# Output projection of the second layer: from fp32 products to three fp32r products on split weights and split attention outputs

## The edit

The eight tiles of the layer's output projection become kind p: they are split by ScalarE and VectorE. yT_odd goes; the transposed outputs are written as a high part into hT_hi (ScalarE) and a low part into hT_lo (VectorE, from the same PSUM bank). orow moves from the arena to xn, since w_lo is now in use at that time. row_project_odd takes the place of row_project in this layer: three products for each earlier one, all of a tile's products for one t before the next t. ScalarE's list gets the high parts of tiles 0 and 1 between the warm-up root and take_o(5), and those of tiles 2 to 7 behind the six copies. VectorE's list gets the low part of tile 0 ahead of the last sums of squares; behind the six scalings the six low parts of the outputs with the low part of tile 1 after the third; then those of tiles 2 to 7.

```
--- before.py
+++ after.py
@@ -96,7 +96,7 @@
         if name == "peer":
             kinds += ["u"] * NJ + ["v"] * NJ
         else:
-            kinds += ["p" if name in ("mix_in", "query") else "d"] * n
+            kinds += ["p" if name in ("mix_in", "query") or (name, layer) == ("mix_out", 1) else "d"] * n
     seen, out = {k: 0 for k in "dpuv"}, []
     for k in kinds:
         out.append((k, seen[k]))
@@ -241,8 +241,7 @@
         vrow = area(6144, NT, D)
         ckT = area(9216, 8, P)
         cv = area(10240, D)
-        orow = area(11264, NT, D)
-        yT_odd = area(1024, DC, T)
+        orow = xn
         pe_ = area(17408, 2, 2, T)
         pT = area(18944, 2, NT, P)
         krow = area(19712, D)
@@ -383,6 +382,7 @@
         on_root = sem("on_root")
         on_ready = sem("on_ready")
         oT_ready = sem("oT_ready")
+        y_odd_high = sem("y_odd_high")
         y_odd_ready = sem("y_odd_ready")
         keys_in = sem("keys_in")
         fin_in = sem("fin_in")
@@ -423,8 +423,8 @@
         def xT_pair_at(c):
             return ps[:, 2 + c // 2, 256 * (c % 2):256 * (c % 2) + 256]
 
-        def mix_y(layer):
-            return proj[:, YT_EVEN:YT_EVEN + DC, :] if layer == 0 else yT_odd
+        def mix_y():
+            return proj[:, YT_EVEN:YT_EVEN + DC, :]
 
         block = ctx.enter_context(nc.Block())
 
@@ -637,11 +637,9 @@
                         mm.then_inc(multiplied, 1)
                         beside(nb * 4 + q)
 
-            def row_project(g0, act, order, beside=None, before=None):
+            def row_project(g0, act, order, beside=None):
 
                 for n, (nb, q) in enumerate(order):
-                    if before:
-                        before(n)
                     g = g0 + n
                     pe.wait_ge(landed[g % RING], 16 * (g // RING + 1))
                     w = ring[:, g % RING, :].rearrange("p (c n) -> p c n", c=2)
@@ -656,6 +654,23 @@
                     mm.then_inc(multiplied, 1)
                     if beside:
                         beside(n)
+
+            def row_project_odd(g0):
+
+                for n, (nb, q) in enumerate(MIX_OUT1):
+                    if n in (0, 2):
+                        pe.wait_ge(y_odd_ready, 3 + 3 * (n // 2))
+                    hi, lo = (y.rearrange("p (c n) -> p c n", c=2) for y in split_landed(g0, n))
+                    for t in range(NT):
+                        ts = slice(t * P, (t + 1) * P)
+                        for cc in range(2):
+                            c = 2 * q + cc
+                            for m, (l_, r_) in enumerate(((hT_hi, hi), (hT_hi, lo), (hT_lo, hi))):
+                                mm = pe.matmul(ps[:, 3 * nb + t, :], l_[:, c, ts], r_[:, cc, :],
+                                               start=(c == 0 and m == 0), stop=(c == DC - 1 and m == 2))
+                        if q == 3 and t < NT - 1:
+                            mm.then_inc(rows_done, 1)
+                    mm.then_inc(multiplied, 1)
 
             def gate_rows(n, rows=range(4)):
 
@@ -1063,11 +1078,6 @@
                         mm = pe.transpose(ps[:, b, c * P:(c + 1) * P], orow[:, t, (4 * hf + c) * P:(4 * hf + c + 1) * P], ident)
                     mm.then_inc(oT_ready, 1)
 
-            def y_odd_in(n):
-
-                if n in (0, 2):
-                    pe.wait_ge(y_odd_ready, 3 + 3 * (n // 2))
-
             def peer(layer):
                 at = stage_tiles(layer)["peer"]
 
@@ -1173,13 +1183,13 @@
                 if layer == 0:
                     project(0, at["mix_in"], 26, 0, beside=rwkv_prep)
                     rwkv_units()
-                    row_project(at["mix_out"], mix_y(0), MIX_OUT0, beside=last_norm)
+                    row_project(at["mix_out"], mix_y(), MIX_OUT0, beside=last_norm)
                 else:
                     project(2, at["mix_in"], 16, 42, rotated=16)
                     pe.wait_ge(proj_taken, 42 + 16)
                     row_project_hT(at["mix_in"] + 16, beside_v)
                     attention()
-                    row_project(at["mix_out"], mix_y(1), MIX_OUT1, before=y_odd_in)
+                    row_project_odd(at["mix_out"])
                 norm_T(2 * layer + 1)
                 project(2 * layer + 1, at["query"], 16, proj_base(layer))
                 gate_rows(2 * layer + 1)
@@ -1418,15 +1428,20 @@
                         exps(n + 2)
                     if n >= 5 and n % 4 == 1:
                         take_o(n // 4 - 1)
+                mo = stage_tiles(1)["mix_out"]
                 act.activation(root_warm, ft("eps", 0), ACT.Sqrt)
+                for n in range(2):
+                    high(mo + n)
                 take_o(5)
                 act.wait_ge(on_sums, 1)
                 act.activation(odiv, oss, ACT.Sqrt).then_inc(on_root, 1)
                 for b in range(6):
                     hf, t = b // 3, b % 3
                     act.wait_ge(oT_ready, b + 1)
-                    act.activation(yT_odd[:, 4 * hf:4 * hf + 4, t * P:(t + 1) * P], ps[:, b, :].rearrange("p (c m) -> p c m", c=4),
-                                   ACT.Copy, scale=lamc[:, 3:4]).then_inc(y_odd_ready, 1)
+                    act.activation(hT_hi[:, 4 * hf:4 * hf + 4, t * P:(t + 1) * P], ps[:, b, :].rearrange("p (c m) -> p c m", c=4),
+                                   ACT.Copy, scale=lamc[:, 3:4]).then_inc(y_odd_high, 1)
+                for n in range(2, 8):
+                    high(mo + n)
 
             def peer(layer):
                 at = stage_tiles(layer)["peer"]
@@ -2059,7 +2074,9 @@
                         lowest(n + 2)
                     if n >= 6 and n % 4 == 2:
                         square_sums(n // 4 - 1)
+                mo = stage_tiles(1)["mix_out"]
                 chained(dve.scalar_tensor_tensor(odiv, sum_p[:, 0, :], NORM_EPS, sum_p[:, 0, :], ALU.mult, ALU.mult))
+                low(mo)
                 chained(square_sums(5))
                 dve.scalar_tensor_tensor(oss, oss, 1.0 / P, odiv, ALU.mult, ALU.add).then_inc(on_sums, 1)
                 dve.wait_ge(on_root, 1)
@@ -2069,6 +2086,16 @@
                     o3 = orow[:, t, 512 * hf:512 * hf + 512].rearrange("p (h e) -> p h e", h=4)
                     n0 = HEADS.index((t, 4 * hf))
                     tt(o3, o3, bc(odiv[:, n0:n0 + 4], 2, P), ALU.mult).then_inc(on_ready, 1)
+                for b in range(6):
+                    hf, t = b // 3, b % 3
+                    if b == 3:
+                        low(mo + 1)
+                    yT = [a[:, 4 * hf:4 * hf + 4, t * P:(t + 1) * P] for a in (hT_hi, hT_lo)]
+                    dve.wait_ge(y_odd_high, b + 1)
+                    dve.scalar_tensor_tensor(yT[1], ps[:, b, :].rearrange("p (c m) -> p c m", c=4), lamc[:, 3:4], yT[0].bitcast(F32),
+                                             ALU.mult, ALU.subtract).then_inc(y_odd_ready, 1)
+                for n in range(2, 8):
+                    low(mo + n)
 
             def rank(layer, t, lows):
```

18 lines of the change are left out of this document (8 added, 10 removed).

## The computation

```
o = softmax-difference attention, 8 heads of 128 columns     # (tokens, 8, 128)
o = rmsnorm(o, subln) * (1.0 - lam_init)
y = o.reshape(tokens, 1024) @ w_out_odd                      # 1024 x 1024
x = x + gate * y
h = rmsnorm(x, norm_ffn) * (1 + scale) + shift               # then the PEER mixer
```

## Baseline

| | us |
|---|---|
| median of 3 runs | 3228.75 |
| lowest, highest | 3225.45, 3230.9 |
| profiled execution, its own time | 3223.86 |
| its span | 3222.0 |

### Its profile

The page is one execution under the profiler, slowest core; times in us unless marked ns, Lnnn a source line. Parts: engine busy times, 40 slices in busy tenths (PEclk is TensorE's granted clock), DMA queues, the critical chain, the costliest instruction groups (busy, mean ns, idle before and its releaser), DMA issues.

```text
span 3222.0 us, 53166 instructions
## 1 busy us (share of the span) xinstructions
PE 3117.9 (97%) x20890; PEld 2735.9 (85%) x20890; DVE 2004.2 (62%) x4274; ACT 1157.8 (36%) x1592; POOL 11.2 (0%) x23
## 2 busy tenths in 40 slices
PE   7999989999999999999999979999999999999998
PEld 4967768999999998888887966999999998888887
DVE  3864544587878636566656564487878735666566
ACT  4521103354444532222223353345454532222222
POOL 0000000000000000000000000000000000000000
PEclk9999989999999999999999989999999999999999
DMA  6345503456565766666673303356565675666763
GB/s 233 110 160 179 199 24 141 128 183 214 183 210 178 253 200 217 203 224 224 206 238 127 118 14 131 117 174 221 166 228 170 227 253 176 224 225 205 238 206 132
DMA packets 280795, 585.05 MB, mean 182 GB/s; under 512 B 17616, under 2 KB 181584, under 8 KB 274208
## 3 DMA queue, kind: packets, MB, share of 16 engines
q1 hardware_dynamic: 139808, 424.38, 39.1%
q10 hardware_dynamic: 139008, 151.00, 14.2%
q0 software_dynamic: 1792, 7.01, 0.6%
HBM read 478.77 MB, written 103.55 MB: 181 GB/s over the span
## 4 chain that ended last, share of the span: by engine, by line
PE 90%; DVE 7%; DMA 1%; ACT 1%; issue 1%; SPq 0%; DVEq 0%; ACTq 0%
PE ps L1135 33%; PE ps L574 13%; PE ps L576 13%; PE ps L575 13%; PE ps L1111 4%; DVE arena L1544 3%; PE ps L652 3%; DMA ring<-in_ada 1%; PE ps L547 1%; PE ps L635 1%; PE ps L785 1%; PE ps L762 1%; PE ps L774 1%; DVE w_lo L1544 1%; PE ps L721 1%; PE ps L1084 1%
## 5 line engine op out<-in xcount | busy, mean ns | idle before, releaser
L1544 DVE TENSOR_TENSOR w_lo<-ring,w_hi 128x1024 fp32r<-128x1024 f32 x568 | 692.0, 1220 | 341.6 <-ACT w_hi L1204 340.9
L574 PE MATMUL ps<-hT_hi,w_hi 128*128 128x384 f32 x2576 | 872.5, 339 | 0.0
L575 PE MATMUL ps<-hT_lo,w_hi 128*128 128x384 f32 x2576 | 860.8, 334 | 0.0
L576 PE MATMUL ps<-hT_hi,w_lo 128*128 128x384 f32 x2384 | 797.1, 334 | 0.0
L1204 ACT ACTIVATE w_hi<-ring 128x1024 fp32r<-128x1024 f32 x370 | 391.7, 1060 | 982.0 <-PE ps L576 783.5
L1135 PE MATMUL ps<-w_lo,ga_hi 128*128 128x512 f32 x1512 | 596.6, 395 | 0.0
L1135 PE MATMUL ps<-w_hi,ga_lo 128*128 128x512 f32 x1512 | 596.5, 395 | 0.0
L1135 PE MATMUL ps<-w_hi,ga_hi 128*128 128x512 f32 x1512 | 596.5, 395 | 0.0
L1544 DVE TENSOR_TENSOR arena<-arena 128x512 bf16<-128x512 bf16 (+7 forms) x943 | 429.2, 514 | 104.2 <-PE ps L1111 94.5
L1492 ACT ACTIVATE w_hi<-ring 128x1024 fp32r<-128x1024 f32 x224 | 238.2, 1064 | 697.8 <-PE ps L1135 655.9
L574 PEld LDWEIGHTS ps<-hT_hi,w_hi 128*128 128x128 f32 x2576 | 483.6, 188 | 2.9 <-issue 2.5
(11 more groups left out here) (299 smaller groups left out, 2225.3 us busy)
## 6 DMA issues: line engine op xcount, KB each, us to landing
ring<-in_u SPq DMA_DIRECT2D x256, 512.0 KB, 3.7
ring<-in_v SPq DMA_DIRECT2D x256, 512.0 KB, 3.3
ring<-in_ada SPq DMA_DIRECT2D x96, 512.0 KB, 4.5
act_dram<-arena SPq DMA_DIRECT2D x256, 192.0 KB, 3.9
g_dram<-arena ACTq DMA_DIRECT2D x48, 1024.0 KB, 4.2
arena<-g_dram ACTq DMA_DIRECT2D x32, 1536.0 KB, 9.4
arena<-act_dram ACTq DMA_DIRECT2D x32, 1536.0 KB, 14.7
ring<-in_mix_in SPq DMA_DIRECT2D x42, 512.0 KB, 3.2
```

Source lines behind the costliest of these rows:

```text
L574: pe.matmul(out, hi[:, c, :], hT_hi[:, c, :], start=(c == 0), stop=False)
L575: pe.matmul(out, hi[:, c, :], hT_lo[:, c, :], start=False, stop=False)
L576: mm = pe.matmul(out, lo[:, c, :], hT_hi[:, c, :], start=False, stop=(c == DC - 1))
L1544: return dve.tensor_tensor(out, a, b, op)
```

## Expected

TensorE, busy 97% of the span, was taken to bound the kernel. Terms of -8.4, +2.0, +0.2, 0 and +0.15 us, plus 0.15 for the clock, gave -5.9 us: 3222.9 us from 3228.75, range 3217.5 to 3227.

## On the chip

Change in run time: -0.28%.

The changed kernel has a median of 3224.21 us over 12 runs (3218.59 to 3227.44); the kernel before, timed in the same session, 3230.25 us. The ratio is 0.9972, with a 95% interval of 0.9959 to 0.9985: about 9 us less, between 5 and 13. The two medians lie only 6.0 us apart. Three of the twelve executions of the kernel before took 3241 to 3246 us and none of the changed kernel took over 3227.44, and these three pull the ratio down; nothing shows that their extra time lies in the changed stage. The time lies in the forecast range. The ratio is past the 0.2% that I had called hard to tell from none, but its interval reaches to both sides of it; a second set of 12 runs gave 0.9986 (0.9972 to 0.9999), about 4.5 us, with the medians 4.0 us apart. The profiled execution took 3227.39 us, span 3225.5 us. That is 3.5 us longer than the profiled span of before, though the kernel is faster.

What follows compares the result with a forecast made beforehand.

Steps and rivals of the forecast that it cites:

- Term 1: Output projection on TensorE: 144 records at 0.2267 us take 33.0 us in place of 41.4, so -8.4 us.
- R2: Rival: weight loads set the projection's pace, 27.1 us for the products, -11.4 us in all (3217.4); chance 0.04.
- Term 2: ScalarE's two high parts ahead of the last attention output's copy delay that copy and what follows: +2.0 us.
- Term 3: Transposed outputs written in two parts, by ScalarE and VectorE, ahead of the projection: +0.2 us, bounds 0 and 0.5.
- Term 4: The other weight tiles' splits are covered, 0 us; a 3 us cover at the query projection's second half.
- Term 5: Projection's tail: VectorE's residuals late at the hand-over as row blocks come 1.36 us apart, +0.15 us, bounds 0 and 0.4.
- The sum: All terms together -6.05 us, plus 0.15 for the clock: -5.9 us, 3222.9 us at the median.
- R1: Rival: TensorE's clock rises too late at the projection's start, +1.6 us, result about -4.3 us (3224.5); chance 0.15.
- R4: Rival: no effect, the saved time returns in the query projection, whose tiles 0 and 1 are split later; chance 0.04.

Runs made afterwards that it cites:

- again_before: The kernel before, unaltered, profiled a second time: 51.44 us from the root's table load to the reciprocal behind the projection (51.73 in the first profile).
- two_products: Changed kernel with the third product (hT_lo, hi) left out of the projection, output not the reference's: 34.84 us from table load to reciprocal, against 44.88.
- highs_early: Changed kernel with the high parts of tiles 0 and 1 two steps earlier in ScalarE's list: 42.99 us from table load to reciprocal; 0.9972 of before.
- four_highs: Changed kernel with four high parts in place of two ahead of take_o(5): 46.80 us from table load to reciprocal, against 44.88.
- before_warm: Kernel before plus filler, 26 transposes of a constant by TensorE ahead of the last scaling: 49.99 us from table load to reciprocal; 0.9987 of before.
- highs_early_warm: highs_early plus the filler of before_warm, order of the projection unchanged: 43.02 us from table load to reciprocal; 0.9961 of before.
- lows_doubled: Changed kernel with the low parts of tiles 2 to 6 computed twice, once into unused memory: 44.89 us from table load to reciprocal, against 44.88.
- interleaved: highs_early with tile 0's products begun after three transposed blocks, the other three transposed behind tile 0: 43.23 us from table load to reciprocal.
- interleaved_warm: interleaved plus 26 filler transposes of a constant by TensorE: 41.64 us from table load to reciprocal; 0.9977 of before.

## Looking back

### Why the prediction was right, and where it was not

**Term 1** said 33.0 us for 144 records and -8.4 us. On the chain it is 32.97 and 41.24, and from the first record to the reciprocal 32.98 and 41.47 (41.40 in again_before): -8.4 us. The pitch came from the value projection, and two_products shows that it is the pitch, not the splits, that sets the length. R2 is out: shorter weight loads don't set it. The estimate of 31.1 us from the isolated gap in the Trainium skill, "TensorE: Matmul & The Clock Gate", section "Back-to-back issue gap", was 1.9 us short, and that of 18.9 us from the sustained figure 14 us.

**Term 2** said +2.0 us. The two high parts cost 1.9, shown from both sides by highs_early and four_highs; from the table load to the first scaling the change came to +1.8 (4.34 us before, 6.16 after, each in both profiles).

**Term 3** is the step that missed. It said +0.2, with bounds 0 and 0.5, and a first matmul 5.2 to 5.7 us after the first transpose. In both profiles of the changed kernel it came 4.99 us after. From the first scaling to the first record of the projection it is 5.92 us before (5.70 in again_before) and 5.74 in both profiles after: -0.07 in the mean. VectorE's low parts I had priced rightly: they end 5.7 us after the first scaling, and I had said 5.6 to 5.8. What failed is what ends last. I had let the six blocks of transposes at the lower clock level end at 5.9 us and set the start in both kernels, and had put 0.2 us behind them. Measured, the clock returned 3 us after the transposes began, so they took 4.27 us and ended at 5.0 (4.42 and 5.2 in the second profile); VectorE's list, 3.70 + 1.99 us, set the start, and 0.06 us lay behind it. The early return of the clock is luck. With the late return of four_highs the transposes are the later again, at 5.78 us, which is no +0.2 either. before_warm and highs_early_warm show the change of limit.

**Term 4** said 0: TensorE waits for no low part of a weight tile, and lows_doubled shows that this holds with 6 us more in VectorE's list. The cover of 3 us at the second half is 3.06 in the profile.

**Term 5** said +0.15 and was 0.0: the last record ends at 1976.19 and the reciprocal starts at 1976.21. A residual takes 1.33 us in two_products, where VectorE is behind and does not wait, and not the 1.42 that I added up; the blocks come 1.36 us apart, so it keeps up. two_products shows the effect where the blocks come faster.

**The sum** was -5.9 and is -6.7 us by the stretch (-6.85 in the first pair of profiles). Of the 0.8 us, 0.15 was put in for the clock, 0.15 is term 5, about 0.2 term 2, about 0.3 term 3 and less than 0.1 term 1. The timed difference of 9 us, with an interval of 5 to 13, contains both; a second set says 4.5, and the medians of the two sets 6.0 and 4.0. That the whole of 9 us is real is not shown, and no row of the profiles supports more than 6.9.

**The chances.** By stretch the gain is 0.21%, right on the bound of 0.2%, so the forecast's even hand between faster (0.40) and same (0.55) was about fair; by the ratio of the first set of runs it fell on faster, by its medians (0.19%) just short of it. R1, the late clock, did not happen in either profile of the changed kernel, and that is luck: in four_highs the clock came back 2 us later. It did happen in interleaved, where the projection began earlier, at a price of 1.1 us (tile 0 takes 5.45 us there and 4.37 in interleaved_warm). Of R4 there is no sign: the cover of 3 us that it needed gone is there.

### What to carry to other kernels

A matrix product at full rate can be priced from any product of the same shape and types in the same trace, and here that gave the large term within 0.1 us; the small terms depend on which engine's list ends last, so when work is added to one engine beside another, add up both lists and take the later. An engine's first idle gap ahead of the critical step is the place for preparatory copies, not the spot where the prepared data are needed. Where a change is 0.2% and the rest of the program scatters by 21 us, compare the stretch it touches between two fixed instructions, not totals.

### What the runs showed of the hardware

Nearly the same instructions ahead of the changed stage took from 1919.14 to 1940.20 us. One cause is the clock. In highs_early TensorE's clock stayed low inside the scan stage of the first layer although it was busy nearly all the time; the first fence is 350 to 375 us of highs_early, the second the same of the changed kernel.

```profile
350.00:375.00 25.00, 24.48 (x259) 0.52 0.16 58
```

```profile
350.00:375.00 25.00, 24.25 (x458) 1.00 0.27 89
```

In these 25 us the one executed 259 matmuls and the other 458, of the same stage. highs_early_warm (0.53) and four_highs (0.54) have it too, in the same 25 us; the other ten profiles have 0.93 to 1.00 there. These three are the ones that reach the changed stage last, at 1937 to 1940 us. No edit goes with it: the three interleaved profiles have the same early high parts as highs_early and do not show it, four_highs has none and does, and all edits lie 1.5 ms later. Why it comes in this place the runs do not show. The Trainium skill, page "TensorE: Matmul & The Clock Gate", section "What's actually happening", has the gate's sampling run free of the kernel; the traces agree in so far as the same code runs at the one level in some executions and at the other in others. The second surprise is the issue of a transfer of 1536 KB by ScalarE near 1130 us, which holds ScalarE up for 4.7 us in one profile of each kernel and for 8.35 and 8.6 us in the other; its cause stays open.
